# Half of the first two token tiles' eviction on VectorE at other places, and the last results stored in halves

### What is the reference?

```python
def layer_norm(x, g, b):
    mu = x.mean(-1, keepdims=True)
    var = jnp.mean(jnp.square(x - mu), -1, keepdims=True)
    return (x - mu) * lax.rsqrt(var + LN_EPS) * g + b
...
def grouped_moe(h, router_w, router_b, w_gate, w_up, w_down):
    # s: router scores; top group of 4, top 2 experts in it; gates: (tokens, 16)
    out = jnp.zeros_like(t)
    for e in range(N_EXPERTS):
        he = jax.nn.silu(t @ w_gate[e]) * (t @ w_up[e])
        out = out + gates[:, e:e + 1] * (he @ w_down[e])
...
for layer in range(DEPTH):
    ...
    x = layer_norm(ALPHA * x + (1.0 + g_a) * mix, ln_g[layer, 0], ln_b[layer, 0])
    h = x * (1.0 + sc_f) + sh_f
    ffn = grouped_moe(h, ...)
    x = layer_norm(ALPHA * x + (1.0 + g_f) * ffn, ln_g[layer, 1], ln_b[layer, 1])
```

### Which lines change?

Three edits. VectorE now takes the last four blocks of tile 0 too, between the one-hot matrices of experts 10 and 11. Its half of tile 1 comes ahead of the slot copies of tiles 3 to 11, no longer behind them. The last step of the final layer norm is two instructions of 512 columns each, and each half is stored by a DMA of its own.

```diff
@@ -730,9 +730,11 @@
             general(1)
             answers_back(1)
             for i in range(NT):
-                sp.wait_ge(ln_done, 3 * NT + i + 1)
-                sp.dma_start(t["out"][0, i * P:(i + 1) * P, :], X[:, i, :]).then_inc(stored, 16)
-            sp.wait_ge(stored, 16 * NT)
+                for h in range(2):
+                    cols = slice(h * 512, (h + 1) * 512)
+                    sp.wait_ge(ln_done, 3 * NT + 2 * i + h + 1)
+                    sp.dma_start(t["out"][0, i * P:(i + 1) * P, cols], X[:, i, cols]).then_inc(stored, 16)
+            sp.wait_ge(stored, 32 * NT)
 
 
         @block.gpsimd
@@ -1277,8 +1279,7 @@
 
                     if r:
                         pe.wait_ge(S["xact"], n0 + r)
-                    if r > 1:
-                        pe.wait_ge(S["xdve"], n0 - layer + r - 1)
+                        pe.wait_ge(S["xdve"], n0 + r)
                     turn_tokens(Xg[:, r % 2, :], (0, 1)).then_inc(S["xturn"], 1)
 
                 def hidden(r):
@@ -1287,8 +1288,7 @@
                         s = WS[layer][e % SLOTS]
                         pe.wait_ge(landed[s], before_experts[layer][s] + 32 * (e // SLOTS + 1))
                     pe.wait_ge(S["xact"], n0 + r + 1)
-                    if r:
-                        pe.wait_ge(S["xdve"], n0 - layer + r)
+                    pe.wait_ge(S["xdve"], n0 + r + 1)
 
                     if r >= 2:
                         pe.wait_ge(S["hmid"], n0 + r - 1)
@@ -1570,10 +1570,7 @@
 
                 def tokens_in(r):
                     act.wait_ge(S["xturn"], n0 + r + 1)
-                    last = tokens_modulated(ps[0], XgT[:, r % 2], layer, 0)
-                    if r == 0:
-                        last = tokens_modulated(ps[1], XgT[:, r % 2], layer, 4)
-                    last.then_inc(S["xact"], 1)
+                    tokens_modulated(ps[0], XgT[:, r % 2], layer, 0).then_inc(S["xact"], 1)
 
                 def hidden(r):
                     act.wait_ge(S["gu"], n0 + r + 1)
@@ -1825,7 +1822,10 @@
                 dve.wait_ge(ln_in[1], 64)
                 link(nc.vector.scalar_tensor_tensor(x, x, mv[:, i, 0:1], lng, ALU.subtract, ALU.mult))
                 dve.wait_ge(ln_rstd, NT * n + i + 1)
-                nc.vector.scalar_tensor_tensor(x, x, mv[:, i, 2:3], lnb, ALU.mult, ALU.add).then_inc(ln_done, 1)
+                for h in range(2):
+                    cols = slice(h * 512, (h + 1) * 512)
+                    nc.vector.scalar_tensor_tensor(x[:, cols], x[:, cols], mv[:, i, 2:3], lnb[:, cols], ALU.mult, ALU.add)\
+                        .then_inc(ln_done, 1)
 
             def fold_norm(layer):
 
@@ -1872,6 +1872,14 @@
                 j, = stage[f"quarters{layer}.1"]
                 arrived(j)
                 nc.vector.tensor_copy(quarter_scores[:, 256:512], bank(j)[:, 256:512]).then_inc(evac["D"], 1)
+
+            def tokens_in(layer, r):
+                dve.wait_ge(M["xturn"], TILES * layer + r + 1)
+                for k in range(4, KD):
+                    last = nc.vector.tensor_scalar(XgT[:, r % 2, k, :], ps[1][:, (k - 4) * P:(k - 3) * P],
+                                                   adaC[:, layer, 3, k:k + 1], adaC[:, layer, 2, k:k + 1],
+                                                   ALU.mult, ALU.add)
+                last.then_inc(M["xdve"], 1)
 
             def route(layer):
 
@@ -1950,6 +1958,8 @@
 
                 def mark(q):
                     for e in ROUTED[q]:
+                        if e == EPG + 7:
+                            tokens_in(layer, 0)
                         last = one_hot(e)
                     last.then_inc(onehot_ready[layer], 1)
 
@@ -1994,14 +2004,6 @@
             def experts(layer):
                 S, n0 = M, TILES * layer
 
-                def tokens_in(r):
-                    dve.wait_ge(S["xturn"], n0 + r + 1)
-                    for k in range(4, KD):
-                        last = nc.vector.tensor_scalar(XgT[:, r % 2, k, :], ps[1][:, (k - 4) * P:(k - 3) * P],
-                                                       adaC[:, layer, 3, k:k + 1], adaC[:, layer, 2, k:k + 1],
-                                                       ALU.mult, ALU.add)
-                    last.then_inc(S["xdve"], 1)
-
                 def hidden(r):
                     dve.wait_ge(S["silu"], n0 + r + 1)
 
@@ -2024,10 +2026,10 @@
 
                 for r in range(TILES):
                     hidden(r)
+                    if r + 1 < TILES:
+                        tokens_in(layer, r + 1)
                     if r == 0:
                         collect(layer, 2)
-                    if r + 1 < TILES:
-                        tokens_in(r + 1)
                     if r:
                         answer(r - 1)
                     if r == 2:
```

### What did one profiled run look like?

One profiled execution on the slowest core, in us unless ns is written; L12 is line 12 of the kernel. 1 busy time (PEld: TensorE's weight loads), 2 busy tenths in 40 slices (PEclk: granted clock), 3 DMA queues, 4 the chain that ended last, 5 costly groups with the idle time before them and its releaser, 6 DMA issues.

```text
span 1099.1 us, 16349 instructions
## 1 busy us (share of the span) xinstructions
PE 962.4 (88%) x6297; PEld 487.9 (44%) x6297; DVE 510.8 (46%) x1301; ACT 288.4 (26%) x818; POOL 231.8 (21%) x316
## 2 busy tenths in 40 slices
PE   5999997989898889879999938999989879999940
PEld 4446763555555544453333316445544453333310
DVE  1245833575658634462333246444434462333327
ACT  1122213454545620211211103244530211112100
POOL 4100111343434510011112101054530010211101
PEclk9999998989999999889999978999999979999985
DMA  8999963245533043355899655020352364899742
GB/s 321 405 358 364 382 248 115 96 135 202 201 96 97 1 188 158 139 204 219 344 418 401 247 212 174 17 79 20 110 210 121 129 248 171 330 414 405 299 162 103
DMA packets 65742, 234.83 MB, mean 214 GB/s; under 512 B 7959, under 2 KB 22383, under 8 KB 51163
## 3 DMA queue, kind: packets, MB, share of 16 engines
q1 hardware_dynamic: 56540, 210.29, 50.3%
q0 software_dynamic: 9120, 23.43, 5.8%
HBM read 223.10 MB, written 25.27 MB: 226 GB/s over the span
## 4 chain that ended last, share of the span: by engine, by line
PE 80%; DVE 9%; DMA 5%; issue 3%; ACT 2%; POOL 1%; SPq 0%; POOLq 0%; DVEq 0%; ACTq 0%
PE ps L903 71%; PE ps L1098 4%; PE ps L1267 2%; DMA tokens<-X 2%; DVE X L2046 1%; DVE WORK L1773 1%; DMA O<-answers 1%; PE ps L1171 1%; PE ps L1305 1%; DMA WORK<-tokens,slot_rows 1%; DMA X<-in_x 1%; ACT WORK L1522 1%; DVE stats L2051 1%; ACT HT L1563 1%; DMA answers<-WORK,slot_rows 0%
## 5 line engine op out<-in xcount | busy, mean ns | idle before, releaser
L903 PE MATMUL ps<-ring,HT 128*32 128x512 f32 (+2 forms) x1856 | 294.1, 591 | 7.9 <-DVE HT L2000 5.5
L903 PE MATMUL ps<-HT,ring 128*128 128x512 f32 x320 | 152.7, 614 | 4.7 <-ACT G L1510 3.1
L903 PEld LDWEIGHTS ps<-ring,HT 128*32 128x32 f32 (+1 forms) x1856 | 93.3, 117 | 117.0 <-issue 108.2
L1522 ACT ACTIVATE WORK<-WORK,mins 128x128 f32<-128x128 f32 (+5 forms) x192 | 101.2, 528 | 134.6 <-DVE mins L1773 134.5
L903 PE MATMUL ps<-ring,O 128*128 128x512 f32 (+1 forms) x288 | 118.9, 572 | 0.7 <-ACT O L1547 0.7
L805 POOL TENSOR_SCALAR WORK<-WORK,small,GT 128x128 f32<-128x128 f32 (+3 forms) x128 | 84.4, 670 | 149.7 <-DVE small L1781 149.5
L903 PE MATMUL ps<-KTV,HT 128*32 128x512 f32 x576 | 89.5, 616 | 6.2 <-ACT HT L1563 6.2
L903 PEld LDWEIGHTS ps<-HT,ring 128*128 128x128 f32 x320 | 57.2, 191 | 77.0 <-issue 73.9
L1098 PE MATMUL ps<-ident,WORK 128*128 128x128 f32 x432 | 67.2, 284 | 21.1 <-ACT G L1534 15.1
L903 PEld LDWEIGHTS ps<-ring,O 128*128 128x128 f32 x288 | 55.9, 206 | 60.1 <-issue 59.2
L1098 PEld LDWEIGHTS ps<-ident,WORK 128*128 128x128 f32 x432 | 50.6, 144 | 67.2 <-issue 37.8
(11 more groups left out here) (236 smaller groups left out, 1084.8 us busy)
## 6 DMA issues: line engine op xcount, KB each, us to landing
ring<-in_ada_w SPq DMA_DIRECT2D x80, 512.0 KB, 5.6
ring<-in_moe_w_gate SPq DMA_DIRECT2D x24, 1024.0 KB, 11.8
ring<-in_moe_w_up SPq DMA_DIRECT2D x24, 1024.0 KB, 14.3
ring<-in_moe_w_down SPq DMA_DIRECT2D x24, 1024.0 KB, 9.6
KTV<-in_moe_w_gate SPq DMA_DIRECT2D x8, 1024.0 KB, 9.3
KTV<-in_moe_w_up SPq DMA_DIRECT2D x8, 1024.0 KB, 11.3
KTV<-in_moe_w_down SPq DMA_DIRECT2D x8, 1024.0 KB, 12.3
ring<-in_ada_w SPq DMA_DIRECT2D x2, 3072.0 KB, 18.9
```

The source lines that it names most:

```text
L903: return nc.tensor.matmul(out, lhsT, rhs, start=start, stop=stop)
L1522: last = nc.scalar.activation(p, p, ACT.Exp, scale=-1.0, bias=mins_of[:, u % 4, a:a + 1], accum_out=sums_of[:, u % 4, a:a + 1])
```

### How long did it take before?

| | |
|---|---|
| time, median of 3 runs | 1101.96 us (1101.94 to 1102.5) |
| the profiled execution | 1100.84 us, span 1099.1 us |
| TensorE busy | 962.4 us, 88% of the span |
| VectorE busy | 510.8 us, 46% |
| ScalarE busy | 288.4 us, 26% |
| chain that ended last | TensorE 80%, VectorE 9%, DMA 5% |
| gate and up matmuls of tile 1, and of a later tile | 8.71 us, 7.00 us |
| granted clock, 499.6 to 502.4 us; 502.4 to 505.7 us; 505.7 to 511 us | 0.99; 0.50; 1.00 |
| last instruction of VectorE | starts at 1093.16 us, takes 1.28 us |

### What happened to the run time?

The edit hardly moved the run time (-0.49%).

| | before | after |
|---|---|---|
| time, median of 5 runs each on the same chip | 1101.96 us | 1097.11 us (1094.19 to 1098.22) |
| ratio, with its 95% interval | | 0.9951 (0.9936 to 0.9966) |
| the profiled execution; its span | 1100.84; 1099.1 us | 1094.19; 1092.5 us |
| chain that ended last | TensorE 80%, VectorE 9%, DMA 5% | TensorE 80%, VectorE 9%, DMA 4% |

The ratio stands for 3.7 to 7.0 us less. The two profiled executions lie 6.65 us apart, a little more than the medians, so a sum of their steps comes out near the upper end of that interval. The profiled execution of the changed kernel is the fastest of its five.

The account below looks back on a forecast made before the run. TensorE, 80% of the chain that ended last, was taken as the bound, with time to move where it waits before each layer's first two token tiles. Terms -0.3 + 1.4 + 2.5 + 1.0 + 0.5 = 5.1 us gave 1096.9 us, range 1093.5 to 1099.4 us.

Parts of the forecast that it names:

- first tile, layer 0: Layer 0's first token tile: VectorE, amid twelve one-hots, ends its four evictions at 488.5 us against ScalarE's 488.2: 0.3 us lost.
- first tile, layer 1: Layer 1's first token tile: seven one-hots are done before the transposes end, so the eviction split is clean: 1.4 us gained.
- second tile's shorter wait, both layers: Second token tile: with both halves starting together TensorE goes on 1.25 us earlier in each layer, 2.5 us gained.
- clock kept behind that wait: After the second tile's gap: a shorter gap may keep the clock, 1.7 us per layer, even bet at best; counted 1 us.
- end of the span: Last tile's halved step and store gain about 0.8 us; seven more VectorE instructions give back 0.3 us: 0.5 us gained.
- The strongest rival: Third tile's gather starts later; at worst landing of 12.1 us TensorE waits some 6 us per layer, 1110 us; slower 0.03.

### Why the prediction of 1096.9 us came true, and where two of its terms missed

The main cause of the gain is the order at the second token tile: VectorE evicts its half of that tile before it copies the later slot lists, so in both layers TensorE goes on earlier behind the first tile, and its clock does not fall. In the traces that is 2.3 us of shorter wait and 3.3 us of matmul time for the two layers together. With this order alone the kernel took 1095.96 us against 1102.5 us for the kernel before, ratio 0.9944 (0.9926 to 0.9962); the whole change has 0.9951 (0.9936 to 0.9966). With the split of the first tile alone it was 0.9997 (0.9981 to 1.0013).

Point by point, forecast and the two traces:

| term | forecast | traces |
|---|---|---|
| first tile, layer 0 | 0.3 us lost | 0.4 us lost |
| first tile, layer 1 | 1.4 us gained | 1.3 us of wait gained, 1.6 us with the matmuls around it |
| second tile's shorter wait, both layers | 2.5 us gained | 2.3 us gained |
| clock kept behind that wait | 1.0 us gained | 3.3 us gained |
| end of the span | 0.5 us gained | 0.4 us lost |

*First tile.* In layer 0 it was forecast that VectorE would turn to the tile only after seven one-hots and end a little later than ScalarE alone had. From the start of the one-hots to the first matmul it took 4.51 us before (483.82 to 488.33) and 4.90 us after. In layer 1, where VectorE was free, the wait between the tile's transposes and its matmuls was 3.1 us in the three traces with ScalarE alone and 1.8 us in the four with the split: 1.3 us less each time. The time from the gather's landing to the end of the first tile's matmuls was 15.7, 14.6 and 16.2 us without and 14.2, 13.6, 13.6 and 14.1 us with the split, on average 1.6 us less, but with a scatter as large: the same eight transposes took 1.14 to 1.96 us and the same 112 matmuls 9.7 to 11.1 us, as long or short as TensorE ran at the lower clock. The two layers together should give 0.9 to 1.2 us, which the timing of the split alone neither confirms nor excludes.

*Second tile.* From the end of the first tile's matmuls to the start of the second's it took 3.96 us in both layers before and 2.79 and 2.80 us after. Confirmed, 0.2 us below the forecast: ScalarE's eviction now ends the wait, and TensorE went on 0.25 us after it, where it went on 0.14 us after VectorE's.

*Clock.* This is the step that was mis-sized: an "even bet at best" that the clock holds through a gap of 1.5 us, 1 us in the sum, where an even bet on 1.7 us in each of two layers would have been 1.7 us. It held in both layers. In layer 0 TensorE idle for 2.74 us was followed by 3.3 us at 0.50 and 64 matmuls in 8.71 us, TensorE idle for 1.56 us by 1.00 and 7.07 us; no gap between the two lengths was tried here. It also held in both layers of the kernel with the new order alone and of the two with GpSimd's last power left out, and fell in both layers where the old order was put back, with matmuls of 8.77 and 8.38 us. That the clock is a cause of its own, and not only another face of the shorter wait, was shown by filling the old gap with matmuls on constants: the granted clock was 1.00 and the 64 matmuls took 7.07 us in both layers, although they were released as late as before. That kernel had a ratio of 0.9984 (0.9971 to 0.9998), in spite of 0.65 us per layer lost to a filler longer than the gap. The Trainium skill, TensorE: Matmul & The Clock Gate, What's actually happening, says that "the default state is throttled, and activity releases the throttle." By that rule matmuls whose results nobody reads should serve as well as useful ones, and the trace with the filler agrees.

*End.* The step that failed: that the last store sets the end, so that storing halves would gain 0.8 us and the extra instructions cost 0.3 us. The halved store did land earlier, 2.0 us after its issue in place of 3.0 us. But GpSimd's drain ended last: it took 7.37 us from the release of GpSimd's last instruction, before and after, and ended 1.2 us after SyncE was through with the stores in the kernel before and 2.1 us after it in the changed one. So nothing was gained there, and the halving of three earlier tiles' last step, 1.41 us where it was 1.28 us, cost 0.4 us of VectorE on the way to that instruction (from the first tile's answers to the end 32.42 us before, 32.86 us after). The halving adds four instructions, not the seven of the forecast. With GpSimd's last power left out (the third tile's value used in its place) the drain was over in time, and from the last tile's statistics to the end it took 6.5 us with halves and 7.3 us with the whole store: the forecast 0.8 us, shown only where the drain is out of the way, and in one trace of each. Counted from the first tile's answers, with what the halves cost the three tiles before, it was 30.5 and 30.9 us, a net 0.4 us. The Trainium skill, Runtime: NRT & Kernel Launch, The ~15µs preamble/postamble breakdown, lists among the stages that the runtime puts behind a kernel a barrier described as "Wait for all engines done". The last instructions traced here, which carry line 103 of the program, show such a wait: before and after the change every engine passes its last semaphore within 0.2 us of the end of GpSimd's drain.

The strongest rival, that the third tile's gather would come too late behind slot copies that end later, did not happen. In layer 0 it was issued at 503.4 us and landed 4.0 us later, and the third tile's transposes started at 507.82 us, straight behind the second tile's matmuls, a margin of about 0.4 us. In the other traces with the new order, and in layer 1, the same gather landed 3.9 to 4.1 us after its issue, 0.3 to 0.5 us ahead of the transposes. The landing of 12.1 us that made this way dear belonged to a later tile's gather; the third tile's took 5.0 us in the kernel before. Whether it is ever late in an execution that was not traced is not known.

That the forecast total of 5.1 us came so close to the measured 4.85 us is in part luck. Its two misses had opposite signs, 2.3 us too little for the clock and 0.9 us too much for the end, but they do not cancel: the terms as traced sum to 6.4 us. The two profiled executions are 6.65 us apart, and that of the changed kernel was the fastest of its five; the medians are 1.8 us closer together. The interval of the ratio, 3.7 to 7.0 us, holds all of these. Where the other executions lose the rest no trace shows.

Left open: what GpSimd does in the 7.3 to 7.4 us of its drain was not tried, beyond the 1.5 us of its last power, and what decides whether the first tile's matmuls in layer 1 run long or short at the lower clock was not found.

### What carries over to other kernels?

Where a matmul engine waits for an eviction, order the evicting engine's queue by what the matmuls need next, and put bookkeeping that is needed later (here slot lists for a gather) behind it. Price such a gap twice: its own length, and the time at the lower clock behind it; here, in each layer, 1.2 us of shorter wait came with 1.7 us less of matmul time. Look too at how late the bookkeeping may be; here 0.3 to 0.5 us were left. Before the last store is made faster, look at which engine ends last; an engine with a long drain has to be given its last instruction early.

### What did the runs show of the hardware that was not expected?

- TensorE idle for 2.74 us (2.73 us once) was followed by a granted clock of about 0.5 in both layers of the kernel before and of the one with the split alone, after a stretch with the clock at 1.00 in which it was busy with 48 matmuls of 12 columns and ten of 128 columns. TensorE idle for 1.56 to 1.59 us at the same place was followed by 64 matmuls in 7.07 us each time, in both layers of four kernels.
- GpSimd's drain at the end of the program took 7.37 us in the kernels with its last power at the end and 7.31 us where that power came a tile earlier, whatever else changed. In the first it set the end of the span, in the second the last store did.
- At the end of the program the two stores of 256 KB landed 2.0 us after issue each, the one of 512 KB 3.0 us after.
